# A two-layer hybrid trunk on eight cores: FFN down projections by rows of the weight between the up units, Q transfers further ahead, attention's first round inside the scan

## The chip, the cores and the metric

The kernel runs on 8 cores of one Trainium2 chip. Every core has its own engines: TensorE (PE, with its weight loads shown apart as PEld), VectorE (DVE), ScalarE (ACT), GpSimd (POOL) and SyncE (SP), which issues nearly all transfers. The time is the device time of one execution in microseconds (us), that of the slowest core. Cores 0 to 3 are die 0, cores 4 to 7 die 1. The granted clock of TensorE is given as a share of full speed.

## The reference

A stream x of 512 tokens by 1024 features (f32) goes through two layers; 256 context tokens stand ahead of it. Each layer is a mixer and then a gated FFN, each between two RMS norms, with shift, scale and gate from a conditioning vector (the modulation, a product with a weight of 1024 x 6144 for each layer).

```python
# layer 0: DeltaNet heads and attention heads from one projection
p = h @ w_in                                  # keys, values, gates | Q, gate, attention Q
o_lat = scan(forward) + scan(backward)        # gated delta rule, 4 heads of 128, chunks of 64
a_lat = rms_norm(o_lat) * w * silu(gate)
b_lat = softmax(q k^T / 8) v                  # 8 query heads, 2 key heads of 64, 768 keys
y = concat([a_lat, b_lat]) @ w_out
# layer 1: short convolution mixer
y = (gate_b * dwconv(gate_c * xt, conv_w)) @ w_out     # from h @ w_in, 3 x 1024 columns
# FFN, both layers: 2816 hidden features
a, v = split(h @ w_up)
y = (silu(dwconv(a, conv_w)) * v) @ w_down
```

dwconv is a depthwise convolution over three neighbouring tokens.

## The kernel before

**Tiling.** Each core computes the output of its own 64 tokens; with their neighbours for the convolutions it works on a window of 72 tokens (NQ). What needs all tokens, the keys, the values and the scan of DeltaNet, every core does for itself. Features lie on the 128 partitions, tokens on the free axis, so that a projection is a row of matmuls with a weight tile of 128 x 128 as the stationary operand. `mm_halves` makes two matmuls of 64 output columns of each tile; an f32 matmul is two records in the trace.

**First part, 0 to 426.6 us.** The projection of keys and values comes in units u = 0 to 4 (split in high and low halves). The window units u = 5 to 10 (Q, gate, attention Q; 1 MB each, tile `q_raw`) are issued by `window_unit` on SP. The modulation weight comes in 96 blocks of 512 KB that matter here as two kinds: blocks 0 to 39 (`mod_load`, tile `mod_blk`) are multiplied by ACT (L1204) and added up by POOL (L2003); blocks from 40 on (`pe_load`, tile `pe_blk`) go to PE (`mod_blocks`, L561). `pe_blk` has seven places. SP issues all this in an order written out by hand; a wait ahead of one transfer holds all behind it.

On PE the last window unit is followed by the modulation columns 3 and 4 (`mod_columns`, L571), `mod_blocks` 40 to 44, `key_products(11)` (L702), `mod_blocks` 45 to 47 (L879) and the first `turned_product`, with which the scan's preparation begins. Meanwhile DVE inverts the triangular matrices of the first chunks in 31 pairs of steps (L1631, L1634), "the elimination". The scan has six steps of two chunk directions; PE's part is the loop `for s in range(NT)`, DVE and ACT have loops in step with it. `oe` counts the two last outputs of the scan that DVE has taken.

Attention runs in two rounds r = 0, 1: `att_scores(r)` (L914), DVE's `largest` (L1770), `max_turned` (L925), `row_max` (L1775), `max_rows` (L933), DVE's `lowered` (copy L1781, subtraction L1786), ACT's `exponentials` (L1323), `att_out(r)` (L950), `reciprocal_sums` and `attended`. Scores and `largest` of round 0 stand in the last scan step; the rest stands behind the scan. `delta_out` makes DeltaNet's normed output on DVE (sums of squares from PE L1004, ACT square root L1331, reciprocal L1888).

**Second part, 426.6 to 713 us.** Ninety-six weight units stream through a ring of 17 places of 1 MB: 4 of w_out, 22 of up and 16 of down for layer 0, 12 and 4 of the short-conv mixer, 22 of up and 16 of down for layer 1. SP's `unit(u)` waits until PE has finished unit u - 17 (`tile_b`). An up unit is 256 output columns (two tiles) by all 1024 rows. A down unit is one output tile of 128 columns by half of the rows (11 x 128, 704 KB), so that the eight output tiles come one after the other through two accumulator banks:

```python
for t in range(KC):
    for part in range(2):
        for k in range(DOWN_K):
            mm_halves(ytile(t), ring[...][:, k * P:(k + 1) * P], mid[:, part * DOWN_K + k, :], ...)
```

Every finished tile is squared and scaled by ACT (`out_tile`, L1336 to L1343), and PE sums the squares of tile t - 1 while tile t is made. Between the stages lies a `boundary`: the last sum, a reciprocal, the residual and the next norm, some 6.6 us. Gates: `up_gates` (DVE) and `up_down` (ACT) turn the up tiles of group i (four tiles) into two tiles of `mid`, counted by `group`.

Of the kernel before, what the change touches and what calls it, by code (L numbers as in the profile page):

```python
# [60 lines left out]
DOWN_K = FC // 2  # L61
B_WOUT = 0
B_UP0 = B_WOUT + D_MODEL // UW
B_DOWN0 = B_UP0 + 2 * D_FF // UW
B_SCIN = B_DOWN0 + 2 * KC
B_SCOUT = B_SCIN + 3 * D_MODEL // UW
B_UP1 = B_SCOUT + D_MODEL // UW
B_DOWN1 = B_UP1 + 2 * D_FF // UW
B_UNITS = B_DOWN1 + 2 * KC
# [12 lines left out]
def hybrid_trunk(nc, A, out):  # L82
    ctx = ExitStack()
    with ctx:
# [37 lines left out]
        def region(name, cols, at, dt=F32):  # L122
# [38 lines left out]
                  enumerate([x_at + 4 * K, x_at + 8 * K, slot_at[2], slot_at[4], slot_at[4] + 4 * K, slot_at[0], slot_at[0] + 4 * K])]  # L161
# [9 lines left out]
        oT = view(place("oT", HEADS * NQ, F32, slot_at[1]), "p (h t) -> p h t", t=NQ)  # L171
# [30 lines left out]
        Vt = view(region("Vt", NT * P, 104), "p (n t) -> p n t", t=P)  # L202
# [6 lines left out]
                enumerate([slot_at[i] for i in (0, 2, 3, 4, 5)] + [R + K * a for a in (0, 8, 16, 24, 56, 64, 72, 80)]  # L209
                          + [slot_at[1]] + [R + K * a for a in (32, 40, 48)])]  # L210
# [146 lines left out]
        GROUPS_FFN, GROUPS_SC = FC // 2, KC // 2  # L357
# [16 lines left out]

        def scores_of(g):
            return PS[:, 2 * g * 512:(2 * g + 2) * 512].rearrange("p (b x) -> p b x", b=2)[:, :, 0:3 * 2 * NQ]
# [3 lines left out]

        IS_DOWN = [B_DOWN0 <= u < B_SCIN or u >= B_DOWN1 for u in range(B_UNITS)]

        def tiles_until(u, r=1):

            return sum(1 if d else 2 for d in IS_DOWN[:u]) + (1 if IS_DOWN[u] else r + 1)

# [12 lines left out]
        def ytile(t):  # L399

            return bank(4 + t % 2, NQ)

# [3 lines left out]
        def _(sp):  # L406
# [28 lines left out]
            def pe_load(i):  # L435
# [7 lines left out]
                elif i == MOD_PE + 5:  # L443
                    sp.wait_ge(sem("tile"), 2 * (U_SPLIT + 5))
# [51 lines left out]
            def unit(u):  # L496


                if u == 0:
                    sp.wait_ge(sem("mod_used"), N_MOD - MOD_PE)  # L500
                if u == 1:
                    sp.wait_ge(sem("XF"), 2 * NT)
                if u == 4:
                    sp.wait_ge(sem("oe"), 2)
                if u == 13:
                    sp.wait_ge(sem("on"), 2 * HEADS)
                if u == 14:
                    sp.wait_ge(sem("att_out"), 2)
                if u >= RING:
# [1714 lines left out]
```

## Time and profile before

| | us |
|---|---|
| median of 3 runs | 721.78 (719.96 to 721.87) |
| the profiled execution | 715.65 |
| its span on the slowest core (3) | 713.2 |
| spans of the other cores | 699.0 to 712.9 |
| PE busy on the core of the page | 548.9 (77%) |
| DVE, ACT, POOL busy | 303.5, 234.0, 146.7 |
| HBM read | 157.30 MB, 221 GB/s over the span |

The profile is of one execution. Its busy shares are means over parts that differ: in the first part the scan and the elimination keep DVE and PE in turn, in the second part weights stream. The stretches named here were cut at the boundaries: 446.3 to 512.6 is up of layer 0, 512.6 to 554.2 down of layer 0, 560.8 to 599.8 the short-conv input, 621.9 to 683.2 up of layer 1 and 683.2 to 707.3 down of layer 1. A wait "<- issue" is idle time for which the profile shows no releaser.

### The profile page before, as it was taken

The numbers are of one execution on the slowest core, as the hardware profiler recorded it, in microseconds if no ns is written. First come the engines' busy times: TensorE is split into PE (matmuls) and PEld (weight loads), VectorE is DVE, ScalarE is ACT, GpSimd is POOL, SyncE is SP. The second block draws the span as 40 slices with busy tenths as digits, with TensorE's granted clock in tenths as the row PEclk, the third lists the DMA queues.
The fourth block names the chain that finished last, engine by engine and source line by source line (L and its number), as shares of the span: only waits on it lengthen the run. The fifth ranks groups of instructions, "written<-read, shape, count | busy, mean of one in ns | idle before, by whom it ended". The sixth has DMA issues, their size and how long they took to land.

```text
span 712.9 us, 19878 instructions; the slowest of 8 cores (699.0 to 713.2 us)
## 1 busy us (share of the span) xinstructions
PE 548.9 (77%) x8980; PEld 490.8 (69%) x8980; DVE 303.5 (43%) x733; ACT 234.0 (33%) x496; POOL 146.7 (21%) x94
## 2 busy tenths in 40 slices
PE   1439969899965496898999967778776676687796
PEld 0117759898865375787888857778766675687786
DVE  0439445064489968975644462312200311222201
ACT  2315385885684661101112233211101210321112
POOL 1100034726643642135532200000000000000000
PEclk9968998699987786889999969889989899889999
DMA  8961736446618890043662599998999999788830
GB/s 241 337 203 45 198 127 207 119 177 196 233 60 311 250 314 30 1 136 125 215 237 85 194 321 335 331 352 312 294 322 341 342 341 323 286 266 278 279 131 19
DMA packets 30468, 158.87 MB, mean 223 GB/s; under 512 B 3760, under 2 KB 4528, under 8 KB 19504
## 3 DMA queue, kind: packets, MB, share of 16 engines
q1 hardware_dynamic: 30384, 157.61, 66.6%
q8 instruction: 70, 1.15, 0.7%
q14 instruction: 14, 0.11, 0.1%
HBM read 157.30 MB, written 0.29 MB: 221 GB/s over the span
## 4 chain that ended last, share of the span: by engine, by line
PE 55%; DVE 16%; issue 10%; DMA 8%; ACT 7%; SPq 3%; POOL 1%; DVEq 0%; POOLq 0%
PE ps L531 17%; PE ps L532 15%; DMA w_raw<-in_hyb 7%; DVE blocks_inv L1634 3%; DVE sub_prod L1631 3%; PE ps L561 3%; PE ps L820 2%; PE ps L675 2%; PE ps L843 2%; ACT blocks L1245 1%; PE ps L822 1%; PE ps L571 1%; PE ps L538 1%; PE ps L539 1%; PE ps L540 1%
## 5 line engine op out<-in xcount | busy, mean ns | idle before, releaser
L531 PE MATMUL ps<-h_win,ring 128*64 128x72 f32 x1792 | 133.0, 242 | 20.9 <-issue 14.9
L531 PEld LDWEIGHTS ps<-h_win,ring 128*64 128x64 f32 x1792 | 130.0, 152 | 23.6 <-issue 23.6
L532 PE MATMUL ps<-h_win,ring 128*64 128x72 f32 x1792 | 133.1, 242 | 16.4 <-issue 16.4
L532 PEld LDWEIGHTS ps<-h_win,ring 128*64 128x64 f32 x1792 | 129.9, 152 | 17.1 <-issue 17.1
L2003 POOL TENSOR_TENSOR mod_acc<-mod_acc,mod_blk 128x1024 f32<-128x1024 f32 x35 | 83.0, 2373 | 138.5 <-ACT mod_blk L1204 135.3
L532 PE MATMUL ps<-mid,ring 128*64 128x72 f32 x704 | 50.5, 234 | 11.8 <-issue 11.8
L532 PEld LDWEIGHTS ps<-mid,ring 128*64 128x64 f32 x704 | 48.8, 144 | 9.3 <-issue 9.3
L531 PEld LDWEIGHTS ps<-mid,ring 128*64 128x64 f32 x704 | 48.7, 144 | 7.3 <-issue 7.3
L531 PE MATMUL ps<-mid,ring 128*64 128x72 f32 x704 | 50.4, 234 | 3.8 <-issue 3.8
L1458 DVE SCALAR_TENSOR_TENSOR gate<-ps,vec,gate 128x71 f32<-128x71 f32 x88 | 21.6, 287 | 66.3 <-ACT gate L1368 65.5
L1204 ACT ACTIVATE mod_blk<-mod_blk,cvec 128x1024 f32<-128x1024 f32 x35 | 38.9, 1139 | 15.0 <-DMA mod_blk<-in_mod_w 15.0
L1917 DVE RECIPROCAL rstd_post<-rstd_post 128x72 f32<-128x72 f32 x4 | 2.4, 602 | 93.2 <-ACT rstd_post L1347 93.2
L1634 DVE TENSOR_TENSOR blocks_inv<-blocks_inv,sub_prod 128x31 f32<-128x31 f32 (+15 forms) x62 | 38.3, 618 | 2.1
L1368 ACT ACTIVATE gate<-ps,vec 128x72 f32<-128x72 f32 x44 | 11.7, 316 | 81.1 <-PE ps L532 81.1
L1339 ACT ACTIVATE squares<-ps 128x72 f32<-128x72 f32 x32 | 7.4, 230 | 93.2 <-PE ps L532 93.2
L1631 DVE TENSOR_TENSOR sub_prod<-blocks_inv,blocksT 128x31 f32<-128x31 f32 (+15 forms) x62 | 33.6, 542 | 0.9
L592 PE MATMUL ps<-mod_raw_a,cvec 128*32 128x512 f32 x64 | 13.1, 944 | 21.6 <-DMA mod_raw_a<-in_mod_w 21.6
L2023 POOL TENSOR_TENSOR dn_xt<-blocksT,const 128x512 f32<-128x512 f32 x12 | 18.3, 1533 | 52.7 <-DVE blocksT L1639 28.4
L675 PE MATMUL ps<-const,dn_small 128*128 128x128 f32 x176 | 25.9, 294 | 4.1 <-DVE S L1704 2.2
L531 PE MATMUL ps<-h_window,q_raw 128*64 128x72 f32 x192 | 16.9, 256 | 14.6 <-DMA q_raw<-in_hyb 10.4
L538 PE MATMUL ps<-h_hi,w_hi 128*128 128x512 f32 x64 | 26.5, 415 | 1.7 <-DVE conv_right L1474 1.7
L531 PEld LDWEIGHTS ps<-h_window,q_raw 128*64 128x64 f32 x192 | 15.6, 163 | 15.9 <-DMA q_raw<-in_hyb 10.7
(298 smaller groups left out, 1337.5 us busy)
## 6 DMA issues: line engine op xcount, KB each, us to landing
ring<-in_up SPq DMA_DIRECT2D x44, 1024.0 KB, 11.5
ring<-in_down SPq DMA_DIRECT2D x32, 704.0 KB, 6.0
mod_blk<-in_mod_w SPq DMA_DIRECT2D x40, 512.0 KB, 6.4
pe_blk<-in_mod_w SPq DMA_DIRECT2D x40, 512.0 KB, 6.1
ring<-in_sc_in SPq DMA_DIRECT2D x12, 1024.0 KB, 11.1
mod_raw_a<-in_mod_w SPq DMA_DIRECT2D x8, 1024.0 KB, 25.6
q_raw<-in_hyb SPq DMA_DIRECT2D x6, 1024.0 KB, 10.1
w_raw<-in_hyb SPq DMA_DIRECT2D x5, 1024.0 KB, 8.8
```

The lines of the kernel that those rows point to most:

```text
L531: mm(dst[0:H64], w[:, 0:H64], x, start=start, stop=stop)
L532: return mm(dst[H64:P], w[:, H64:P], x, start=start, stop=stop)
L538: mm(dst, hi, xh[:, k, :], start=k == 0, stop=False)
L561: n = mm(mod_bank[B32 * j:B32 * (j + 1)], cvec[:, k, :], pe_blk[pe_place(i)][:, MW * j:MW * (j + 1)], start=k == 0, stop=k == KC - 1)
L675: i = mm(bank(b, P, h * P), smallv[:, 0, n, 4 * d + h:4 * d + h + 1].to_broadcast([P, P]), C(C_TRI + d), start=True, stop=True)
L820: i = mm(bank(4 + d, P, h * P), vT[:, h, chunk(k)], C(C_NEG), start=True, stop=k < 2)
L1204: nc.scalar.activation((mod_place(i) if k else mod_acc[q % 2])[:, :], mod_place(i)[:, :], ACT.Copy, scale=cvec[:, k, 0:1]).then_inc(sem("m ...
L1458: return V.scalar_tensor_tensor(out=dst, in0=src, scalar=w, in1=dst, op0=ALU.mult, op1=ALU.add)
L1631: V.tensor_tensor(p, x[:, 0:j + 1, j:j + 1].to_broadcast(shape), f[:, j, j + 1:B32].unsqueeze(1).to_broadcast(shape), ALU.mult).then_inc(s ...
L1634: V.tensor_tensor(x[:, 0:j + 1, j + 1:B32], x[:, 0:j + 1, j + 1:B32], p, ALU.subtract).then_inc(sem("elim"), 1)
L2003: G.tensor_tensor(mod_acc[q % 2][:, :], mod_acc[q % 2][:, :], mod_place(i)[:, :], ALU.add).then_inc(sem("mod_sum"), 1)
L2023: G.tensor_tensor(dst[:, :, :].rearrange("p h (q j) -> p h q j", j=B32), a, mask, ALU.mult).then_inc(sem("ex"), 1)
```

## The change

1. **FFN.** The down weight is stored as 11 units of 256 rows by all 1024 output columns (1 MB), in one array with the up units: up group 0, then up group i followed by down unit i - 1, and the last down unit. PE's new `down_part` adds a unit's two k-rows to all eight output tiles, which stay open in banks 4 (tiles 0 to 4) and 5 (tiles 5 to 7). ACT squares and DVE scales each bank as a whole at the end, and all eight sums of squares are made in the boundary. There are 86 units in place of 96.
2. **SP's order.** The window units 6 to 10 are spread further ahead among the modulation blocks. Two places of `pe_blk` lie elsewhere, and block 45 waits for the modulation columns. The first w_out unit stands ahead of block 47, the second ahead of block 56. The ring's places are in another order, and one more unit can be issued before `oe`.
3. **Attention.** The values are turned ahead of the scan. Of round 0, scores, largest values, row maxima and lowering all stand inside the last scan step; `delta_out` is split, its reciprocal behind `lowered(1)` and the rest behind `reciprocal_sums(1)`.

```diff
@@ SP @@
-            for u in range(U_SPLIT + 1, U_G):
+            for u in range(U_SPLIT + 1, U_G + 1):
                 window_unit(u)
-            for i in range(28, 34):
+            for i in range(28, 32):
                 mod_load(i)
-            for u in range(U_G, U_WOUT - 1):
-                window_unit(u)
-            for i in range(34, MOD_PE):
+            window_unit(U_G + 1)
+            for i in range(32, 34):
+                mod_load(i)
+            window_unit(U_AQ)
+            for i in range(34, 36):
                 mod_load(i)
             window_unit(U_WOUT - 1)
-            for i in range(MOD_PE, MOD_PE + 7):
+            for i in range(36, MOD_PE):
+                mod_load(i)
+            for i in range(MOD_PE, MOD_PE + len(pe_blk)):
                 pe_load(i)
...
                 elif i == MOD_PE + 5:
-                    sp.wait_ge(sem("tile"), 2 * (U_SPLIT + 5))
+                    sp.wait_ge(sem("mod_done"), MOD_EARLY)
...
                 if u == 0:
+                    sp.wait_ge(sem("tile"), 2 * (U_AQ + 1))
+                if u == 1:
+                    sp.wait_ge(sem("Z"), z_count(1, 0, 1))
+                if u == 2:
                     sp.wait_ge(sem("mod_used"), N_MOD - MOD_PE)
-                if u == 1:
+                if u == 4:
                     sp.wait_ge(sem("XF"), 2 * NT)
-                if u == 4:
+                if u == 5:
                     sp.wait_ge(sem("oe"), 2)
...
-            for i in range(MOD_PE + 7, N_MOD):
+            unit(0)
+            for i in range(MOD_PE + len(pe_blk), MOD_PE + 2 * KC):
                 pe_load(i)
-            for u in range(B_UNITS):
+            unit(1)
+            for i in range(MOD_PE + 2 * KC, N_MOD):
+                pe_load(i)
+            for u in range(2, B_UNITS):
                 unit(u)
@@ PE, the scan and attention @@
+            values_turned()
             for d in range(2):
                 keys_turned(d)
...
                 if not more:
-                    values_turned()
+                    att_scores(0)
                 scores(k)
...
                 if not more:
                     mod_columns(len(MOD_VECS) - 1)
-                    att_scores(0)
+                    for g in range(A_KV):
+                        max_turned(0, g)
...
                 if not more:
                     for g in range(A_KV):
-                        max_turned(0, g)
+                        max_rows(0, g)
                 outputs(k + 1)
...
-            for g in range(A_KV):
-                max_rows(0, g)
+            att_scores(1)
             for h in range(HEADS):
...
-            att_scores(1)
             att_out(0)
@@ PE, the FFN @@
+            def down_part(f, i, g0):
+
+                u = down_unit(f, i)
+                unit_in(u)
+                pe.wait_ge(sem("group"), g0 + i + 1)
+                for t in range(KC):
+                    for k in range(2):
+                        n = mm_halves(ydown(t), ring[u % RING][:, k * D_MODEL + t * P:k * D_MODEL + (t + 1) * P], mid[:, 2 * i + k, :],
+                                      start=t % Y5 == 0 and i == k == 0, stop=t in (Y5 - 1, KC - 1) and i == GROUPS_FFN - 1 and k == 1)
+                    if i == GROUPS_FFN - 1 and t in (Y5 - 1, KC - 1):
+                        n.then_inc(sem("down_bank"), 1)
+                if i < GROUPS_FFN - 1:
+                    n.then_inc(sem("tile_b"), 1)
+
+            def up_down(f, g0):
                 for i in range(GROUPS_FFN):
                     bank_ready(g0 + i)
                     for part in range(2):
...
+                    if i == 1:
+                        ytile_free(2 * f + 1, 0)
+                    if i:
+                        down_part(f, i - 1, g0)
+                down_part(f, GROUPS_FFN - 1, g0)
+                boundary(2 * f + 1)
@@ ACT and DVE, the FFN @@
-                for t in range(KC):
-                    out_tile(2 * f + 1, t, u_down + 2 * t + 1, 1)
+                nc.scalar.activation(warm[:, :], eps[:, :], ACT.Sqrt)
+                for b in range(2):
+                    act.wait_ge(sem("down_bank"), 2 * f + b + 1)
+                    nc.scalar.activation(sq[:, half_tiles(b), :], ydown_half(b), ACT.Square).then_inc(sem("ysq"), 1)
...
+                for b in range(2):
+                    dve.wait_ge(sem("ysq"), y_count(2 * f + 1) + b + 1)
+                    V.tensor_tensor(yw[:, half_tiles(b), :], ydown_half(b), bc(post_w[:, 2 * f + 1, half_tiles(b)], NQ),
+                                    ALU.mult).then_inc(sem("yw"), 1)
@@ DVE, attention @@
                 intra(k)
+                if not more:
+                    for g in range(A_KV):
+                        largest(0, g)
...
+                if not more:
+                    for g in range(A_KV):
+                        row_max(0, g)
                 intra(k + 1)
...
+                if not more:
+                    for g in range(A_KV):
+                        lowered(0, g)
                 out_part(k + 1)
...
             for g in range(A_KV):
                 lowered(1, g)
+            delta_scaled()
             attended(0)
             reciprocal_sums(1)
+            delta_out()
             attended(1)
```

## Rows read from the trace of the kernel before

**Rows 1.** Spans of the cores, with mean granted TensorE clock: the slowest core.
```profile
core 3: 713.2 us, clock 0.892
```

**Rows 2.** Windows: us, busy (instructions) by engine, granted clock, DMA share, GB/s.
```profile
446.30:512.60 66.30, 50.91 (x1408) 49.62 (x1410) 15.63 (x69) 11.54 (x37) 0.00 (x0) 0.92 0.92 317
512.60:554.20 41.60, 27.00 (x738) 26.16 (x734) 0.30 (x1) 4.76 (x17) 0.00 (x0) 0.93 0.99 326
560.80:599.80 39.00, 30.23 (x770) 29.57 (x772) 7.06 (x28) 4.56 (x15) 0.00 (x0) 0.85 0.99 339
621.90:669.60 47.70, 39.09 (x1090) 38.50 (x1092) 11.18 (x45) 9.07 (x28) 0.00 (x0) 0.91 0.76 257
669.60:683.20 13.60, 10.68 (x326) 10.23 (x323) 3.55 (x14) 2.57 (x9) 0.00 (x0) 1.00 0.89 305
683.20:707.30 24.10, 23.32 (x739) 23.10 (x734) 0.30 (x1) 4.60 (x17) 0.00 (x0) 1.00 0.07 27
201.90:256.10 54.20, 32.59 (x416) 29.67 (x420) 52.31 (x92) 33.16 (x68) 27.37 (x12) 0.71 0.73 234
244.10:248.20 4.10, 4.09 (x65) 3.95 (x65) 3.88 (x12) 1.44 (x5) 0.10 (x1) 0.50 0.96 359
260.80:261.90 1.10, 1.10 (x36) 1.03 (x33) 0.25 (x1) 1.01 (x3) 1.10 (x2) 1.00 0.97 373
```

**Rows 3.** Waits in 446.3 to 669: us in total, times, longest.
```profile
PE ps L532 <- issue: 30.3, 15, 3.7
...
PE ps L531 <- issue: 21.5, 10, 3.5
```

**Rows 4.** Waits in 683.3 to 707.3.
```profile
PE ps L532 <- issue: 0.8, 1, 0.8
```

**Rows 5.** DMA queues in 446.3 to 669: packets, MB, share.
```profile
q8 instruction: 33, 0.54, 1.0%
```

**Rows 6.** Waits of the whole span, PE for the Q units.
```profile
PE ps L531 <- DMA q_raw<-in_hyb: 14.2, 2, 11.9
```

**Rows 7.** Timeline of DVE, one shape: start, us, line, operation.
```profile
224.11 0.42 DVE L1631 TENSOR_TENSOR sub_prod<-blocks_inv,blocksT 128x252 f32<-128x252 f32 x1
...
228.69 2.47 DVE L1631 TENSOR_TENSOR sub_prod<-blocks_inv,blocksT 128x252 f32<-128x252 f32 x1
```

**Rows 8.** Timeline of POOL, the sums.
```profile
228.32 12.53 POOL L2003 TENSOR_TENSOR mod_acc<-mod_acc,mod_blk 128x1024 f32<-128x1024 f32 x5 [8.64 <-ACT mod_blk L1204]
```

**Rows 9.** Chain of work, 247.5 to 270: start, us, what.
```profile
253.74 4.42 PE ps L561 x40
...
259.39 1.43 PE ps L561 x24
```

**Rows 10.** DMA issues in 209.3 to 212: size, median us to landing.
```profile
q_raw<-in_hyb SPq DMA_DIRECT2D x3, 1024.0 KB, 12.9
mod_blk<-in_mod_w SPq DMA_DIRECT2D x1, 512.0 KB, 15.1
```

**Rows 11.** Timeline of PE on core 2, with idle time before and its releaser.
```profile
249.71 0.64 PE L561 MATMUL ps<-pe_blk,cvec 128*32 128x256 f32 x8 [2.26 <-DMA pe_blk<-in_mod_w]
```

**Rows 12.** DMA issues in 254 to 256.
```profile
pe_blk<-in_mod_w SPq DMA_DIRECT2D x2, 512.0 KB, 4.8
```

**Rows 13.** Timeline of DVE around attention.
```profile
403.07 0.45 DVE L1694 TENSOR_TENSOR oT<-oT,ps 128x288 f32<-128x288 f32 x1 [2.16 <-PE ps L860]
...
404.95 1.12 DVE L1786 TENSOR_TENSOR PT<-ps,max_part 128x432 f32<-128x432 f32 x2
...
417.84 0.31 DVE L1781 COPY max_part<-ps 128x144 f32<-128x144 f32 x1 [0.43 <-PE ps L933]
```

**Rows 14.** Timeline of PE around attention.
```profile
403.91 1.11 PE L933 MATMUL ps<-const,max_of_row 72*128 72x72 f32 x8 [0.88 <-DVE max_of_row L1775]
...
407.50 3.25 PE L914 MATMUL ps<-aq,ak 64*128 64x144 f32 x24 [1.03 <-DVE PT L1786]
...
412.83 1.64 PE L950 MATMUL ps<-PT,Vt 128*64 128x144 f32 x24
```

More of the change, by code:

```diff
@@ L880, in _, with values_turned @@
             pe.wait_ge(sem("ev_a"), 2 * HEADS)
+            def values_turned():
+                pe.wait_ge(sem("M"), 2 * NT)
+                for n in range(NT):
+                    i = tr(bank(4 + n // 4, P, P * (n % 4)), av[:, n * P:(n + 1) * P], ident)
+                i.then_inc(sem("Vatr"), 1)
             for d in range(2):
@@ L896, in _ @@
             late_norm_rows(3)
-            def values_turned():
-                pe.wait_ge(sem("XF"), 2 * NT)
-                for n in range(NT):
-                    i = tr(bank(2 + n // 4, P, P * (n % 4)), av[:, n * P:(n + 1) * P], ident)
-                i.then_inc(sem("Vatr"), 1)
             def att_scores(r):
@@ L1078, in up_down @@
                     for part in range(2):
[L1079 removed]
+                        two_tiles(up_unit(f, i, part), lambda r: gbank(g0 + i, 2 * part + r), h_win,
                                   h_ready(2 * f) if i == 0 and part == 0 else None)
[L1081 to L1095 removed]
+                    if i == 1:
[4 more added lines that the diff above has]
+                boundary(2 * f + 1)
             def mix0_ready(k):
@@ L1327, in _ @@
                 nc.scalar.activation(tmp[h][:, 0:NQ], oT[:, h, :], ACT.Square).then_inc(sem("osq"), 1)
-            for g in range(A_KV):
-                exponentials(0, g)
             act.wait_ge(sem("Vatr"), 2)
@@ L1826, in _ @@
                     rope(s - 1)
-                if not more:
-                    for g in range(A_KV):
-                        largest(0, g)
                 out_part(k)
@@ L1838, in _ @@
                     late_normed(6)
+                if not more:
+                    for g in range(A_KV):
+                        lowered(0, g)
                 out_part(k + 1)
@@ L1897, in _ @@
             for g in range(A_KV):
-                row_max(0, g)
-            for g in range(A_KV):
-                lowered(0, g)
-            delta_out()
-            for g in range(A_KV):
                 largest(1, g)
@@ L2190, in lay_out @@
     for f in range(2):
-        a[f"up{f}"] = np.ascontiguousarray(pairs(units(inp["ffn_w_up"][f], KC, UW), D_FF // UW))
-        a[f"down{f}"] = units(inp["ffn_w_down"][f], DOWN_K, P)
+        up = pairs(units(inp["ffn_w_up"][f], KC, UW), D_FF // UW).reshape(GROUPS_FFN, 2, P, -1)
+        down = units(inp["ffn_w_down"][f], 2, D_MODEL)
+        parts = [up[0]]
+        for i in range(1, GROUPS_FFN):
+            parts += [up[i], down[i - 1:i]]
+        a[f"ffn{f}"] = np.concatenate(parts + [down[-1:]])
     sc = units(inp["sc_w_in"][0], KC, UW)
```

123 lines of the change are left out of this document (63 added, 60 removed).

## The prediction

> **What bounds the kernel now.** I read the spans first: the profiled execution took 715.65 us, its slowest core is core 3 with 713.2 us [rows 1], so 2.4 us lie around the span. The runs shown have a median of 721.78 us, 6.1 us above that execution; every term below is a difference inside the span, and I add their sum to both. About 0.3% (2.2 us) is what a measurement of this kernel can tell from no change.
>
> Then the streaming part, stretch by stretch [rows 2]. The reader is to see that PE is never full while DMA runs at 305 to 339 GB/s (257 in one), and that the pace per weight unit is not the same: 22 up units of layer 0 take 66.3 us, 3.01 each; 16 down units (704 KB) take 41.6 us, which is 3.78 per eleventh of the weight; 12 units of the short-conv input take 39.0, 3.25 each; the first 17 up units of layer 1 take 47.7, 2.81 each, with DMA only 76% busy. When the last transfer is done (683.2 on), the same 16 down units take 24.1 us. So PE is slowed while transfers run. By what? The waits say: not by a ring transfer (no row of PE waiting for the ring is there in 446 to 669), but by "issue", 51.8 us in 25 pieces [rows 3], against 0.8 us once in the last 24 us [rows 4]. In the same stretch the instruction queue moved 33 packets of 16 KB [rows 5]; I read the pieces as PE waiting for its next block of instructions behind weight traffic.
>
> Last the stretch from 201.9 to 256.1, since the Q transfers lie there. PE waits 14.2 us for them [rows 6], but DVE is busy 52.31 of 54.20 us [rows 2] with the elimination, whose steps stretch from 0.42 to 2.47 us while POOL sums modulation blocks [rows 7, 8]. After it PE is on the chain: modulation columns (to 253.74), five modulation blocks (40 to 44), keys, three blocks (45 to 47, to 260.82), and then the first turned product [rows 9].
>
> **The change, part by part.**
>
> **Q transfers in front.** They leave the elimination where it is: DVE has 1.9 us of slack in 54.2, and its own steps, not Q, follow each other. Price at the elimination's end: 0. What moves is PE behind it. Of the 14.2 us, 11.9 are the first wait [rows 6], so 2.3 the second, just ahead of the last Q unit; with that gone the columns end at 253.7 - 2.3 = 251.4. Behind that stop the last Q unit ran at a granted clock of 0.50, the level of 1.2 GHz, for 4.1 us; at 260.8, after unbroken work, it is 1.00, the level of 2.4 GHz [rows 2]. Without the stop it may take half, so the columns end between 249.4 and 251.4; I take 250.4.
>
> **One weight unit ahead of modulation blocks.** The change makes block 45 wait for the end of the columns (its place is now over an accumulator), and puts cos, sin and the first w_out unit (1 MB) on SP's queue between blocks 46 and 47; nothing is moved past another queue. Behind the waiting block 45 on SP stand block 46, cos, sin, w_out and all blocks from 47; PE waits for 47 before the turned product. Bytes from 45 to 47: 3 x 0.5 + 2 x 0.25 + 1.0 = 3.0 MB. The nearest row is the burst of three Q units and a modulation block, 3.5 MB, whose last landed after 15.1 us [rows 10]: 3.0 / 3.5 x 15.1 = 12.9 us. So block 47 lands at 250.4 + 12.9 = 263.3; its matmuls are eight of the 24 that take 1.43 us [rows 9], 0.5 us; the turned product starts at 263.8 instead of 260.82: **+3.0 us**. Core 2 shows such a wait already in the kernel before: PE stood 2.26 us for these blocks [rows 11]. Bounds: at the pace of two blocks alone (4.8 us [rows 12]) there is no wait, and PE gains what it was early, until POOL's first expansion of the factors behind the elimination ends; taken as one of its sums, 12.53 / 5 = 2.5 us [rows 8], that is 256.1 + 2.5 = 258.6: -2.2. With the burst's whole 15.1 us from 251.4 it is 267.0: +6.2. I take the middle because all three parts (bytes, burst, issue in order) are in the diff or a row.
>
> **Attention's first round in the scan.** DVE's two lowerings ((0.31 + 1.12) x 2 = 2.9 us [rows 13]) now precede the last output of the scan, and so do PE's maxima rows (1.1 us [rows 14]). DVE had 2.16 us idle there [rows 13]; so the last output moves by 2.9 - 2.2 + 1.1 = 1.8 us, from 403.07 + 0.45 = 403.5 to 405.3. From there PE is the chain: scores of round 1 3.25, then DeltaNet's sums (1.6, my estimate: half of the scores' 3.25, with 8 matmuls of 128 x 72 for 24 of 64 x 144), then the first round's output, 10.75 to 14.5 = 3.7 before [rows 14], then what lies from there to the second lowering (414.5 to 417.84, 3.4 us [rows 13, 14]): 405.3 + 11.95 = 417.3 for a start that was 417.84. The values' six transposes leave the last scan step for the time ahead of the scan, under 1 us of PE by the same kind of estimate, while ACT makes the factors; I count them at nothing in both places (+0.8 without that cover). Behind the lowering the exponentials and the last output are as before; DeltaNet's reciprocal and scaling now come between them on DVE. **-0.9 us**: 0.5 of that start and 0.4, by my estimate, for the maxima copies, which no longer queue behind round 0's quotient on DVE. Bounds: -2.5 if the DeltaNet part hides whole and DVE's gaps in the last scan step take all; +1.5 if the 1.8 us stay and nothing comes back.
>
> **The FFN by rows of the weight.** Matmuls, columns and bytes are the same (8 tiles by 22 rows either way), in 11 units of 1 MB for 16 of 704 KB. Removed on ACT: 16 small operations per FFN (squares and scaled copies); added: two squares over 360 and 216 columns and on DVE two products. DVE takes 0.31 us for 128 x 144 and 1.12 for two of 128 x 432 [rows 13], so about 1 us for both. They lie off PE's path, except behind the last down unit: there the second product and square (216 columns) stand where one tile's did, about +0.2, and the eight column sums, seven of which were inline, come together: as much more at the boundary as less in the stretch. Net 0 by FFN, +0.5 us at most.
> The new wait: a down unit i needs gate group i, and PE gives that group's DVE and ACT work one up group (6 us) to be done. ACT's two copies, four DVE taps, silu and the product are seven or eight small operations; DVE and ACT are busy 15.63 and 11.54 us over eleven groups [rows 2], 2.5 us a group in all, which the next pair covers; without the cover it is +1 us a group, 11 each.
> The pace is the real question. DMA-bound or fetch-bound, PE runs at the rate of the neighbourhood. Layer 0: 33 units of 1 MB; by the short-conv stretch, the only one with uniform 1 MB units and no lead from before, 3.25 each is 107.3, for 66.3 + 41.6 = 107.9: -0.6. Layer 1: before, the first 17 up units ran at 2.81 with DMA at 76%; a continuous stream at 3.25 for twelve (39.0), with the first five at some 2.5 by my estimate, since the ring is full at the boundary (12.7), gives 51.7 for 47.7: +4.0. The last 16 units took 13.6 + 24.1 = 37.7; at the quiet pace, 24.1 / 11 = 2.19 each, they would take 35.1, and I take the middle, 36.4: -1.3. The stream starts one unit further ahead, a third of a unit by my estimate: -1. Sum 1.1: **+1.1 us**. Bounds: the down units at the pace of the ups, 11 x 3.01 = 33.1 for 41.6, -8.4; layer 1's whole down part under traffic, +5.
>
> Here the Trainium skill speaks against my reading: "Runtime: NRT & Kernel Launch", "Instruction fetch mechanics", says that crossing from one 16 KiB block of instructions to the next is "mostly hidden". The packets agree in size (0.54 MB in 33 [rows 5]), the idle time does not (51.8 us [rows 3]).
>
> **Sum.** 3.0 - 0.9 + 1.1 = +3.2 us: 718.9 us for the profiled execution, and 721.78 + 3.2 = 725.0 for the median.
>
> **Rivals.**
> **A, no net change (721.8).** Block 47 lands before PE needs it or the terms cancel. For it: DMA is only 73% busy in that stretch [rows 2]; against it: the 15.1 us burst.
> **B, the other side: faster (715.5).** Interleaving ends the slow down stretch: its 3.78 per eleventh against 3.01 for ups says that tile-by-tile reading in 704 KB pieces costs something of its own, and -8.4 is what comes back, with layer 1 as before: 3.0 - 0.9 - 8.4 = -6.3. It decides (beyond 2.2 us) when a down unit of layer 0 takes under 3.4 us with the late block as priced: (41.6 - 4.3) / 11. Against it: the down stretch has DMA at 99% and 326 GB/s, the up stretch 92% and 317, so bytes bind both.
> **C, much slower (732.1).** The late block at its full bound and layer 1 under traffic all the way: 6.2 - 0.9 + 5 = +10.3.
> **D, the instruction blocks are hidden (719.3).** Then the idle time goes with the units, one wait on a transfer each: PE was idle 41.6 - 27.0 = 14.6 us in 16 down units [rows 2]; eleven leave 10.0, so 3.0 - 0.9 - 4.6 = -2.5. The page named above is the rule behind it. Against: 0.8 us for as many units once DMA is quiet [rows 4].
>
> **Chances.** Forecast 0.43, A 0.24, B 0.19, C 0.10, D 0.04. Faster by over 2.2 us: B, D and 0.04 of A, 0.27. Within: 0.16 of A and 0.09 of the forecast, 0.25. Slower: 0.34 of the forecast, C, and 0.04 of A, 0.48. The forecast's own range is 722.5 to 728.5; that for 8 in 10 reaches to B and toward C, and leaves out its outer part: 715.5 to 730.5.
>
> **What would show it.** Right: PE waits for a pe_blk transfer of some 3 us just before the turned product; DVE's elimination still ends near 256; attention's end near 425.7; 33 units of layer 0 in about 107 us with "issue" still at about 50 us; DMA busy through layer 1's first half. Wrong: no such wait; down parts in under 3 us; "issue" time that falls by a third; PE waiting for a gate group; a ring transfer that ends PE's idle time.

## The result

The changed kernel is slower. Its median is 734.14 us over four executions (729.26 to 737.54), that of the kernel before 720.87 us on the same chip, the ratio 1.0185 with a 95% interval of 1.0126 to 1.0245. A second measurement on another chip gave 1.0214 (1.0159 to 1.0269): 728.25 against 713.76 us. Forecast were 725.0 us and a range up to 730.5. The sign came out as the likeliest case said, and the loss (13.3 and 14.5 us) is more than four times the forecast of 3.2 us. In some executions of any of these kernels the cores of one die run some per cent longer at a lower granted clock; the ratios compare executions without this.

### The profile page after: what moved, and what is told of

Read it like the earlier page. It is cut to its first block, busy times and chain, and to the rows that moved or that the text cites. A ratio compares the mean times of both kernels' runs of the same rounds, so it can differ in the third digit from the quotient of the medians.

```text
span 730.3 us, 19850 instructions; the slowest of 8 cores (713.4 to 730.3 us)
## 1 busy us (share of the span) xinstructions
PE 568.1 (78%) x8980; PEld 509.7 (70%) x8980; DVE 303.7 (42%) x737; ACT 228.5 (31%) x468; POOL 146.6 (20%) x94
## 4 chain that ended last, share of the span: by engine, by line
PE 56%; DVE 14%; issue 10%; DMA 9%; ACT 7%; SPq 3%; POOL 1%; DVEq 0%; POOLq 0%
PE ps L572 18%; PE ps L573 15%; DMA w_raw<-in_hyb 7%; DVE sub_prod L1682 3%; DVE blocks_inv L1685 3%; PE ps L602 2%; PE ps L863 2%; PE ps L716 2%; PE ps L886 2%; DMA pe_blk<-in_mod_w 1%; ACT blocks L1295 1%; PE ps L865 1%; PE ps L612 1%; PE ps L579 1%; PE ps L580 1%
## 5 line engine op out<-in xcount | busy, mean ns | idle before, releaser
L572 PE MATMUL ps<-h_win,ring 128*64 128x72 f32 x1792 | 146.2, 253 | 22.2 <-issue 16.3
L573 PE MATMUL ps<-h_win,ring 128*64 128x72 f32 x1792 | 146.3, 253 | 16.4 <-issue 16.3
L572 PEld LDWEIGHTS ps<-h_win,ring 128*64 128x64 f32 x1792 | 141.7, 162 | 23.4 <-issue 23.3
L573 PEld LDWEIGHTS ps<-h_win,ring 128*64 128x64 f32 x1792 | 141.8, 162 | 18.1 <-issue 18.1
L2064 POOL TENSOR_TENSOR mod_acc<-mod_acc,mod_blk 128x1024 f32<-128x1024 f32 x35 | 83.1, 2374 | 139.5 <-ACT mod_blk L1254 136.4
L573 PE MATMUL ps<-mid,ring 128*64 128x72 f32 x704 | 54.2, 240 | 7.7 <-issue 7.7
L572 PE MATMUL ps<-mid,ring 128*64 128x72 f32 x704 | 54.3, 240 | 5.5 <-issue 5.5
L573 PEld LDWEIGHTS ps<-mid,ring 128*64 128x64 f32 x704 | 51.4, 150 | 8.8 <-issue 8.8
L1417 ACT ACTIVATE gate<-ps,vec 128x72 f32<-128x72 f32 x44 | 11.7, 317 | 146.4 <-PE ps L573 146.4
L572 PEld LDWEIGHTS ps<-mid,ring 128*64 128x64 f32 x704 | 51.5, 150 | 5.4 <-issue 5.4
L1685 DVE TENSOR_TENSOR blocks_inv<-blocks_inv,sub_prod 128x31 f32<-128x31 f32 (+15 forms) x62 | 36.3, 585 | 2.1
L602 PE MATMUL ps<-pe_blk,cvec 128*32 128x256 f32 x320 | 23.4, 414 | 9.2 <-DMA pe_blk<-in_mod_w 9.2
L716 PE MATMUL ps<-const,dn_small 128*128 128x128 f32 x176 | 26.8, 301 | 4.1 <-DVE S L1755 2.2
L716 PEld LDWEIGHTS ps<-const,dn_small 128*128 128x128 f32 x176 | 23.7, 208 | 5.2 <-DVE S L1755 2.4
```

The source lines that it names most:

```text
L572: mm(dst[0:H64], w[:, 0:H64], x, start=start, stop=stop)
L573: return mm(dst[H64:P], w[:, H64:P], x, start=start, stop=stop)
L602: n = mm(mod_bank[B32 * j:B32 * (j + 1)], cvec[:, k, :], pe_blk[pe_place(i)][:, MW * j:MW * (j + 1)], start=k == 0, stop=k == KC - 1)
L716: i = mm(bank(b, P, h * P), smallv[:, 0, n, 4 * d + h:4 * d + h + 1].to_broadcast([P, P]), C(C_TRI + d), start=True, stop=True)
L1685: V.tensor_tensor(x[:, 0:j + 1, j + 1:B32], x[:, 0:j + 1, j + 1:B32], p, ALU.subtract).then_inc(sem("elim"), 1)
L2064: G.tensor_tensor(mod_acc[q % 2][:, :], mod_acc[q % 2][:, :], mod_place(i)[:, :], ALU.add).then_inc(sem("mod_sum"), 1)
```

## The profile after

The profiled execution took 732.05 us. Its slowest core is core 2; the cores fall in two groups some 14 us apart, of which one core each is shown.

```profile
core 2: 730.3 us, clock 0.851
core 3: 715.2 us, clock 0.861
```

The chain of waits of core 2 ahead of the first turned product (start, us, what) answers to [rows 9]:

```profile
247.33 3.48 PE ps L612 x32
...
250.82 0.33 SPq L476
...
251.21 0.92 SPq L476
...
252.18 0.42 SPq L526
...
252.65 1.16 SPq L527
...
253.85 2.08 SPq L551
...
255.97 10.76 DMA pe_blk<-in_mod_w
...
266.77 1.08 PE ps L602 x8
```

The reader is to see SP's queue become part of the critical path: the modulation columns end at 250.81 (forecast 250.4), then SP issues blocks 45 and 46, cos, sin and the w_out unit in 5.2 us, and only then block 47, which lands 10.8 us later. PE stands three times for these blocks (timeline of PE, with idle time before):

```profile
257.24 0.64 PE L602 MATMUL ps<-pe_blk,cvec 128*32 128x256 f32 x8 [1.43 <-DMA pe_blk<-in_mod_w]
260.00 1.08 PE L602 MATMUL ps<-pe_blk,cvec 128*32 128x256 f32 x8 [2.12 <-DMA pe_blk<-in_mod_w]
266.77 1.08 PE L602 MATMUL ps<-pe_blk,cvec 128*32 128x256 f32 x8 [5.70 <-DMA pe_blk<-in_mod_w]
```

The windows of core 2 (us, busy by engine, granted clock, DMA share, GB/s) answer to [rows 2]. The first is layer 0's FFN, which was 446.3 to 554.2, 107.9 us; the second is the short-conv input (39.0); the third layer 1's FFN (85.4); the fourth lies around the late block; the fifth is a piece of the streaming part.

```profile
455.20:570.00 114.80, 84.09 (x2120) 82.09 (x2122) 16.43 (x71) 13.62 (x40) 0.00 (x0) 0.83 1.00 333
577.00:614.40 37.40, 32.99 (x774) 32.49 (x776) 7.06 (x28) 4.55 (x15) 0.00 (x0) 0.73 0.84 267
635.50:724.00 88.50, 77.75 (x2118) 76.85 (x2120) 15.28 (x61) 13.63 (x40) 0.00 (x0) 0.86 0.57 193
258.60:282.40 23.80, 15.56 (x140) 13.13 (x142) 6.19 (x19) 7.69 (x17) 6.64 (x6) 0.50 0.65 224
524.90:576.10 51.20, 36.62 (x933) 35.21 (x930) 9.10 (x33) 7.56 (x22) 0.00 (x0) 0.81 0.97 331
```

Three things stand in them. Layer 0's FFN is 6.9 us longer, layer 1's 3.1. Around the late block, from between blocks 45 and 46 on, the clock is at its lower level, 0.50, for 23.8 us. And for most of the time from 519 to 679 us it stands at 0.81, between its two levels, which no row of the kernel before shows.

For the comparison of kernels I read five stretches on each core's timeline and take the mean of eight cores (one profiled execution each): from the end of the elimination (DVE's second transposition) to the first turned product, from there to the scan's last output, from there to the first w_out matmul, and the streaming part with its stages. All in us.

| kernel | ratio to before (95%) | elimination to turned product | scan | to w_out | streaming part | FFN 0 | short conv | FFN 1 |
|---|---|---|---|---|---|---|---|---|
| before | 1 | 2.3 | 144.4 | 23.1 | 282.5 | 105.9 | 52.9 | 85.1 |
| changed, first profile | 1.0185 (1.0126 to 1.0245) | 8.0 | 148.7 | 19.4 | 289.7 | 112.7 | 50.8 | 87.1 |
| changed again | 1.0214 (1.0159 to 1.0269) | 7.3 | 149.2 | 18.8 | 286.3 | 111.5 | 49.9 | 86.9 |
| w_out units behind the blocks | 1.0117 (1.0084 to 1.0150) | 4.8 | 148.1 | 19.0 | 285.5 | 110.8 | 49.5 | 86.8 |
| FFN alone | 1.0135 (1.0074 to 1.0195) | 2.4 | 144.2 | 23.1 | 284.7 | 107.7 | 49.6 | 88.2 |
| SP's order and attention | 1.0116 (1.0054 to 1.0178) | 8.6 | 149.1 | 19.0 | 281.5 | 105.6 | 53.3 | 85.4 |
| attention alone | 0.9958 (0.9904 to 1.0013) | 2.3 | 147.5 | 20.6 | 280.3 | 103.7 | 52.8 | 85.5 |
| attention and Q order | 0.9940 (0.9877 to 1.0003) | 0.9 | 150.0 | 21.6 | 279.4 | 103.3 | 53.0 | 85.2 |
| the same again | 1.0014 (0.9954 to 1.0075) | 1.2 | 148.2 | 19.9 | 281.9 | 104.9 | 52.9 | 86.4 |
| down units behind the ups | 1.0130 (1.0039 to 1.0221) | 7.4 | 148.3 | 18.9 | 286.4 | 111.6 | 49.8 | 87.0 |
| blocks as before, FFN changed | 1.0113 (1.0027 to 1.0199) | 1.4 | 149.0 | 19.8 | 288.1 | 111.5 | 50.2 | 87.2 |
| twelve units ahead | none | 8.3 | 148.9 | 19.0 | 284.3 | 103.3 | 49.7 | 93.2 |
| half the bytes, FFN changed | none | 7.9 | 148.7 | 19.0 | 235.5 | 81.8 | 40.2 | 75.1 |
| half the bytes, FFN before | none | 8.1 | 148.4 | 19.3 | 232.5 | 81.3 | 40.0 | 73.3 |

The row "half the bytes, FFN changed" is the first of its two runs. "Twelve units ahead" has no ratio, because only two of its executions can be compared (729.88 and 733.60 us); the stages of its profile differ by no more than 1 us between the dies, and its windows below are read on a core that had no stretch at 0.81. Cores with such a stretch between 112 and 276 us, ahead of the streaming part, stand in the profiles of "attention and Q order" (2 cores), "the same again" (2), "blocks as before, FFN changed" (4) and "twelve units ahead" (4).

Every variant below, "FFN alone" and "attention alone" included, keeps the change's places of the ring and its waits for the first ring units. No run tells what these do by themselves.

## The experiments

**The changed kernel again.**

> The changed kernel once more, to see whether its granted clock of 0.81 for some 130 us of the streaming part (519 to 679 us) belongs to the kernel or to that execution. Theory 1 (it comes with the kernel, from what the cores do in the FFN stretches): ratio to before 1.014 to 1.022, and again a stretch of 0.81 on all cores. Theory 2 (an accident of that execution): no 0.81, ratio about 1.010.

No stretch at 0.81 in this profile; on every core the records show 1.0 and 0.50 alone, and the ratio is no smaller. So the loss does not need the 0.81: the profiled execution (725.46 us) and one other (724.80) are 11.7 and 11.0 us above the median of the kernel before. What the 0.81 was worth in the first profile is at most the 3.4 us between the two streaming parts (289.7 and 286.3). It may still be part of the median. The other two executions, of 731.04 and 732.92 us, have cores with a mean clock of 0.857 to 0.867. On this chip none of the seven executions of the kernel before had a core below 0.87, and 10 of the 18 of the changed kernel and its first three variants had one; on two other chips 26 of 38 executions of the kernel before had one too. Whether the change makes a lower clock more frequent is not shown. Core 2 of this run, layer 0's FFN and the short conv:

```profile
449.30:564.00 114.70, 81.58 (x2118) 79.52 (x2120) 16.47 (x71) 13.67 (x40) 0.00 (x0) 0.89 1.00 339
571.40:621.40 50.00, 39.00 (x1052) 38.20 (x1052) 7.32 (x28) 7.68 (x30) 0.00 (x0) 0.90 0.89 299
```

**The w_out units behind all modulation blocks.**

```diff
-            unit(0)
-            for i in range(MOD_PE + len(pe_blk), MOD_PE + 2 * KC):
-                pe_load(i)
-            unit(1)
-            for i in range(MOD_PE + 2 * KC, N_MOD):
-                pe_load(i)
-            for u in range(2, B_UNITS):
+            for i in range(MOD_PE + len(pe_blk), N_MOD):
+                pe_load(i)
+            for u in range(B_UNITS):
                 unit(u)
```

> The changed kernel with both early w_out units issued behind all modulation blocks. Theory: block 47 lands about 4 us earlier than in the changed kernel (1 MB less ahead of it), the first turned product starts 3 to 5 us earlier, and the time falls by as much: ratio to before 1.008 to 1.015 instead of 1.0185. Rival: block 45's wait for the columns sets the landing, and the first turned product moves by under 1.5 us.

The elimination is followed by the turned product after 4.8 us instead of 7.3: the megabyte ahead of block 47 costs 2.5 us, less than the 3 to 5 expected and more than the rival's 1.5. The ratio falls from 1.0214 to 1.0117, some 7 us, where the stages of the profiles add up to 4.2 us less; the two executions at a lower clock stand in the larger ratio. Part of the lateness stays, as PE's rows on core 2 show (waits ahead of blocks 45, 46 and 47):

```profile
255.92 0.64 PE L598 MATMUL ps<-pe_blk,cvec 128*32 128x256 f32 x8 [1.62 <-DMA pe_blk<-in_mod_w]
258.65 0.70 PE L598 MATMUL ps<-pe_blk,cvec 128*32 128x256 f32 x8 [2.09 <-DMA pe_blk<-in_mod_w]
261.74 1.08 PE L598 MATMUL ps<-pe_blk,cvec 128*32 128x256 f32 x8 [2.38 <-DMA pe_blk<-in_mod_w]
```

The last wait was 5.70 us, now 2.38; those of blocks 45 and 46, which come from the wait for the columns, are unchanged.

**Blocks and their places as before, all else changed.** The two places of `pe_blk` back in the Q slot, block 45 waiting for a window unit as before, w_out units behind the blocks:

```diff
-                  enumerate([..., slot_at[4] + 4 * K, R + 34 * K, R + 42 * K])]
+                  enumerate([..., slot_at[4] + 4 * K, slot_at[0], slot_at[0] + 4 * K])]
...
-                    sp.wait_ge(sem("mod_done"), MOD_EARLY)
+                    sp.wait_ge(sem("tile"), 2 * (U_SPLIT + 5))
...
```

> The changed kernel with blocks 45 on as before: their two places back in the Q slot, so no wait for the columns, and the w_out units behind all blocks. FFN, attention and Q order stay changed. Theory (terms add): the chain to the last output loses the late block and the low clock behind it, 8 to 10 us, and what stays is attention (-2.6 with these FFNs) and the FFN part (+3.8): ratio 0.998 to 1.004. Rival (the late block is only a part, the rest of the loss sits in the combination): ratio 1.006 or more.

The turned product follows after 1.4 us. So the wait of block 45 is worth 3.4 us (4.8 less 1.4) and the w_out unit 2.5, and against the 2.3 us of before the Q units further ahead gain 0.9. Four cores of this profile had their stretch at 0.81 up to here; the four others alone have 1.0 us in place of 1.4. On core 2 blocks 45 to 47 now run as one piece, with no wait shown:

```profile
263.88 1.79 PE L598 MATMUL ps<-pe_blk,cvec 128*32 128x256 f32 x24
```

But the ratio stayed at 1.0113. The expectation for the whole fell: the streaming part was 288.1 us, 5.6 above before, so that most of what was left lies there. The rival was right.

**FFN alone, and everything but the FFN.** The two halves of the change were run apart.

> Only the FFN part of the change (1 MB down units between the up units), with SP's order and attention as before. Theory 1 (the FFN part lowers the granted clock): +5 to +9 us, ratio 1.007 to 1.013, all in the streaming part, with a stretch of clock 0.81. Theory 2 (the FFN part is neutral and the loss is all in the first part): ratio 1.000 to 1.003.

> SP's order and attention as changed, the FFNs as before. Theory 1: the other half of the loss, +4 to +8 us before the streaming part (late block 47) less about 1 from attention, ratio 1.005 to 1.010, and a streaming part of 279 to 287 us with no clock of 0.81. Theory 2 (the clock follows the first part, not the FFNs): a stretch of 0.81 here too, and a ratio above 1.010.

Both lose: 1.0135 and 1.0116. Without the FFN part the loss is all ahead of the streaming part (8.6 + 149.1 + 19.0 against 2.3 + 144.4 + 23.1: +6.9); with it alone it is all in the streaming part (+2.2), with no granted clock of 0.81 in the profile. The FFN part takes 1.8 us more in layer 0 and 3.1 in layer 1, and gives 3.3 back in the short conv. The ratio of the FFN alone is larger than the +2.2 us of its profile explain (1.0135 is +9.6 us). The profile is of the fastest execution, 716.24 us, 2.5 above the kernel before; the three others that are compared took 724.67 to 725.63 us, each with cores at a mean clock of 0.861 to 0.867, which no execution of the kernel before on this chip had. So of that ratio only some 2.5 us are traced to the FFN's stages. The ratio of the other half, 1.0116, lies above the 1.005 to 1.010 expected; one of its three compared executions had such cores too.

**Attention alone, and with the Q order.** From "everything but the FFN", with SP's order of transfers up to the last modulation block as before, and then with the window units moved.

> Only attention's part, with SP's order and the FFNs as before. From the steps of the last run: the last scan step is 1.7 us longer, the time from the last output to w_out 4.4 shorter (18.7 for 23.1). Theory (the two add, and the streaming part keeps the gain): -2.7 us, ratio 0.995 to 0.998, faster than the kernel before. Rival (the turning of the values ahead of the scan delays the factors by 1 us, and the streaming part takes back the rest): ratio 0.999 to 1.002.

> Attention's part and the window units in the changed order, but block 45 and the w_out units where they were. Theory (the price of SP's order is the wait of block 45 and the unit ahead of block 47, not the Q units): the same as with attention alone within 1 us, ratio 0.994 to 0.998. Rival (the Q order itself costs, because modulation blocks 28 to 39 come later): ratio 1.001 to 1.006.

> Attention's part and the Q order once more, FFNs and blocks as before, for a better interval, beside the same runs of the kernel before. Expected as measured: 0.994, faster by 2 to 6 us, interval clear of 1.

Attention alone lengthens the scan by 3.1 us and shortens the time to w_out by 2.5: its first part is 0.6 us longer, not 0.9 shorter. The streaming part behind it was 2.2 us shorter, all of it in layer 0's FFN (103.7 for 105.9). The intervals of 0.9958 and 0.9940 both include 1, and the repeat gave 1.0014, where 0.994 and an interval clear of 1 had been expected. So these are the best versions tried, and neither is shown to be faster than the kernel before. No ratio shows a cost of the Q order: 0.9 and 1.2 us in place of 2.3 ahead of the turned product, and against attention alone a scan 0.7 to 2.5 us longer.

**Down units behind the up units.** The changed FFN with its eight open tiles and 1 MB units, but not interleaved:

```diff
                 for i in range(GROUPS_FFN):
                     ...
-                    if i:
-                        down_part(f, i - 1, g0)
-                down_part(f, GROUPS_FFN - 1, g0)
+                ytile_free(2 * f + 1, 0)
+                for i in range(GROUPS_FFN):
+                    down_part(f, i, g0)
```

> The changed kernel with its eleven down units of each FFN behind all the up units, in place of between them; eight tiles open as changed. Theory 1 (the loss in the streaming part comes from 1 MB for 704 KB in the ring, so more bytes while PE is in layer 0's FFN): as the changed kernel, layer 0's FFN 109 to 113 us, ratio 1.017 to 1.022. Theory 2 (the interleaving itself, with the gate group's wait): layer 0's FFN back at 106 us, ratio 1.010 to 1.015.

Layer 0's FFN takes 111.6 us, as with the interleaving (111.5), and as theory 1 said; the ratio, 1.0130 (1.0039 to 1.0221), was expected at 1.017 or more by theory 1 and fits theory 2, but its interval holds both. Where the down units stand makes no difference to the stage. What is left of the change there is the 1 MB units and the eight open tiles; that it is the units' bytes is argued from the runs below. Layer 0's FFN on core 1, and the waits of PE in it (in total, times, longest):

```profile
451.00:563.80 112.80, 76.54 (x2118) 74.47 (x2120) 16.49 (x71) 13.65 (x40) 0.00 (x0) 0.93 1.00 343
```

```profile
PE ps L573 <- issue: 21.9, 9, 3.2
...
PE ps L572 <- issue: 14.3, 6, 2.8
```

**Half the bytes, and twelve units ahead.**

```diff
-                sp.dma_start(ring[u % RING][:, :], src)
+                cols = KC * UW if u < RING else KC * UW // 2
+                sp.dma_start(ring[u % RING][:, 0:cols], src[:, 0:cols])
```

> The changed kernel, but from the 18th ring unit on only the first half of every unit's columns is transferred, so 4 KB of each partition's 8; all matmuls stay. Left out: half of the weights from there on, so the output is not the reference's. Theory (PE's idle time called issue is the fetch of instruction blocks behind weight traffic): that idle time in layer 0's FFN falls from 31 us to under 8 and the streaming part from 286 to under 250 us. Rival (the issue time is something in PE's own instruction stream): both stay within 5 us.

The same 16 blocks of instructions are fetched in layer 0's FFN (the instruction queue shows 16 packets with either), but PE's "issue" waits fall from 32.9 us to 7.8, and the FFN from 114.7 to 79.2 us. First the waits on core 2 of the changed kernel again, then the window and the waits of core 2 with half the bytes:

```profile
PE ps L573 <- issue: 17.9, 8, 3.2
...
PE ps L572 <- issue: 15.0, 7, 3.2
```

```profile
454.40:533.60 79.20, 71.28 (x2120) 69.79 (x2122) 16.45 (x71) 13.65 (x40) 0.00 (x0) 0.97 0.78 244
```

```profile
PE ps L574 <- issue: 3.9, 4, 1.8
PE ps L573 <- issue: 3.9, 5, 1.8
```

The waits hang on the traffic, and it is the strongest effect found in this kernel: 50.8 us of the streaming part. Of the 35.5 us that this core's layer 0 FFN got shorter, 25.1 are "issue" waits; 10.3 are PE's busy time (81.58 to 71.28), with the granted clock at 0.97 for 0.89.

That the waits are fetches of instructions the traces show more directly than the two theories ask. On core 2 of the changed kernel again, each of the 15 "issue" waits in layer 0's FFN ended 1.0 to 1.6 us after a 16 KB packet of the instruction queue had landed. The same holds for every such wait above 0.3 us on all eight cores, in the kernel before and in all variants but the one without these waits: 53 to 118 waits a trace, all ended 0.7 to 1.6 us behind a packet. These waits also carry most of layer 0's loss: in the mean core they take 26.8 us in the kernel before and 31.2 in the changed kernel again, 4.4 of the 5.6 us.

```diff
-                    sp.wait_ge(sem("tile_b"), tiles_until(u - RING))
+                    sp.wait_ge(sem("tile_b"), tiles_until(u - 12 if u != B_SCIN + 11 and u - 12 < B_UNITS else u - RING))
```

> The changed kernel, but from the 18th ring unit on SP waits for unit u - 12 in place of u - 17, so that at most 12 MB are ahead of PE, about what the kernel before had while its 704 KB units filled the ring. Theory 1 (the loss in layer 0's FFN is the larger number of bytes moved while PE is in it): layer 0's FFN falls from 111.5 to 104 to 108 us and the bytes in it from 37.3 to 34 MB or less; what is given back comes in layer 1, whole ratio 1.012 to 1.020. Theory 2 (how far ahead the ring is doesn't matter): layer 0's FFN stays within 1.5 us of 111.5.

Core 5, layer 0's and layer 1's FFN:

```profile
453.90:558.10 104.20, 78.37 (x2122) 76.41 (x2124) 16.45 (x71) 13.68 (x41) 0.00 (x0) 0.91 0.92 307
621.60:713.20 91.60, 75.28 (x2118) 74.32 (x2120) 15.28 (x61) 13.65 (x40) 0.00 (x0) 0.92 0.70 243
```

Layer 0 gets 8.2 us faster (103.3, a little below the 104 to 108 expected) and layer 1 6.3 slower. Bytes worked out as rate by time, layer 0's FFN is ordered by what moved while PE was in it: 19.3 MB (244 x 79.2) 79.2 us, 32.0 MB 104.2, 34.5 MB (before, 320 x 107.9) 107.9, 38.7 MB 112.8, 38.9 MB 114.7. From 32.0 to 38.9 MB that is 1.5 us for each MB, from 19.3 to 32.0 it is 2.0. These are single cores, and the order alone would prove little: at 320 to 343 GB/s a stage that is longer for another reason also moves more. It counts because in two of the runs, half the bytes and twelve units ahead, only the transfers were changed. The total is fixed by the weights, so a shallower ring moves most of the loss to another stage: the streaming part was 284.3 us for 286.3.

**Both FFNs with half the bytes.** To tell traffic from code:

> SP's order and attention as changed, the FFNs as before, and from the 18th ring unit on only the first half of each unit transferred. Left out: half of the weights from there on, so the output is not the reference's. Theory 1 (the loss in the streaming part comes from traffic): the streaming part is within 1.5 us of that of the changed kernel with half the bytes (235.5). Theory 2 (it is in the new FFN's own order and boundaries): it is 2.5 to 5 us shorter, 231 to 233.

> The changed kernel with half the bytes once more, on the same chip as the run before it. Left out as there. Expected: 235.5 us for the streaming part as the first time, within 1.

Layer 0's FFN is the same with either code, 81.3 and 81.2 us: its loss of 5.6 us under full traffic goes with the traffic. Layer 1's is 73.3 with the old code and 75.3 with the new, in the mean of the six cores without 0.81. One of the six:

```profile
588.90:665.30 76.40, 70.41 (x2116) 69.53 (x2118) 15.26 (x61) 13.61 (x40) 0.00 (x0) 0.96 0.39 113
```

The earlier run had 75.1 in the mean. So 1.8 to 2.0 us of layer 1 come from the new code itself, as much as its whole loss under full traffic (1.8). The streaming part with the old code, 232.5 us, was 3.0 shorter and so in theory 2's range; of layer 0 theory 1 held, of layer 1 theory 2. The second run's streaming part was 236.7 us, 1.2 above the first and so a little outside what was expected: two of its cores stood at 0.81 for 58 and 71 us, and one of them took 83.1 us for the same work:

```profile
589.50:672.60 83.10, 79.15 (x2118) 78.75 (x2120) 15.36 (x61) 13.59 (x40) 0.00 (x0) 0.82 0.35 104
```

**One matmul of 128 columns for two of 64.**

```diff
+            def mm_whole(dst, w, x, start, stop):
+                return mm(dst[0:P], w[:, 0:P], x, start=start, stop=stop)
...
-                        i = mm_halves(dst(r), wcol(u, k, r), ...)
+                        i = mm_whole(dst(r), wcol(u, k, r), ...)
...
-                        n = mm_halves(ydown(t), ...)
+                        n = mm_whole(ydown(t), ...)
```

> The changed kernel with one matmul of 128 output columns for two of 64 in the ring's tiles: half the PE instructions there, the same bytes and result. Theory (PE stops at instruction blocks): packets on the instruction queue fall from 71 to about 45, and the idle time called issue in the streaming part from 55 us to about 28, even if the matmuls themselves take longer (a full one of 128 x 72 was 0.11 us where a pair of halves was 0.07). Rival (the stops come with bytes or with unit waits, not with instructions): the idle time stays at 50 us or more.

The time was 1056.69 us. Packets on the instruction queue fell from 71 to 49, and no "issue" wait of PE is left in the FFNs, where the theory asked for half. But PE is so slow here that DMA is busy only 40% of the time (the window in the last section), so the run doesn't separate fewer instructions from less traffic; it decides nothing between the two.

## Why the prediction was wrong

- **What bounds the kernel.** Right, and now shown: PE's idle time in the streaming part is the fetch of instructions (each wait ends behind a packet) behind weight traffic (half the bytes: 32.9 to 7.8 us). Rival D fell. Its waits on transfers did not show, and under full traffic the 16 crossings of layer 0's FFN cost about 2 us each, with half of it about half a microsecond. The Trainium skill, "Runtime: NRT & Kernel Launch", "Instruction fetch mechanics", calls the cost of crossing a block "mostly hidden". This case's trace does not agree, with 32.9 us of idle time for 16 blocks.
- **Q transfers in front.** Right: the columns ended at 250.8 (250.4), and the elimination's end hardly moved (254.1 us in the mean of the cores before, 255.7 and 253.5 after).
- **The late block.** Right in place and cause, mis-sized: +3.0 forecast, +5.0 measured in the mean and 267.8 for 260.8, +7.0, between the slowest cores. On core 2 the turned product started 4.0 us later than the 263.8 worked out. The landing is 3.0 of them: 15.9 us from the end of the columns (5.2 us in which SP issues the five transfers ahead of block 47, then 10.8) for the 12.9 that were scaled from a burst by its bytes. The rest is 0.4 us of later columns and 0.6 us of block 47's matmuls, 1.08 us at the clock of 0.50 for 0.5. The bound of +6.2 scaled nothing, but kept the same burst and the same quick matmuls, and was too low too.
- **Attention.** -0.9 forecast, +0.6 measured alone and +0.5 in the whole (scan +4.8, time to w_out -4.3). From the last output to w_out -2.7 was worked out; it was -2.5 alone. The scan was the step that failed: it grew by 3.1 us alone where 1.8 were counted, and by 4.8 in the changed kernel. The low clock around the late block (0.50 for 23.8 us) was nowhere in the prediction; but the scan was as long in runs without a late block, so its share isn't settled.
- **The FFN.** +1.1 forecast, +3.8 measured (+2.2 alone, +5.6 with the blocks as before). Three terms were wrong, and the largest miss of the whole prediction is here: layer 0 at -0.6 was +5.6, because the pace of the short-conv stretch was carried over as a constant per unit, where it goes with the bytes that move meanwhile. The short conv at 0 was -3.0, the other side of the same thing. Layer 1 at +2.7 was +1.8. What one unit more at the start gave (-1 forecast) no run separates. The price of the wait for a gate group was rightly nothing: with the down units behind the ups layer 0 takes the same time.
- **Sum.** The means give 5.0 + 0.5 + 3.8 = +9.3 us against +3.2. Measured were 13.3 and 14.5 us on the medians. For the second chip the cores' spans tell most of the difference: the profiled execution is 11.7 us above the kernel before, 10.0 in the mean core and 1.7 in what the slowest core sees above the mean; the other 2.8 us come with the two executions whose cores ran at a lower mean clock (0.857 to 0.867). The prediction had no term for that, and its cause stays open. For the first chip no spans of the kernel before were kept.
- **Rivals.** B (faster by interleaving) fell: with the same units behind the ups the time is the same. A fell with the late block. C's time, 732.1 us, is the nearest to the measured 734.1, but not for its reasons: it had the late block near its size, and put the other half of the loss in layer 1, which lost 1.8 us where C counted 5.

What stays open: the scan's 1.7 us beyond attention's own 3.1, what in the new code costs layer 1 its 1.8 to 2.0 us, and why the FFN part costs 5.6 us in one combination and 2.2 in another. The bytes go the same way there: in the mean core layer 0's FFN moves 34.0 MB in the kernel before, 36.1 with the FFN alone (107.7 us) and 37.6 in the changed kernel again (111.5 us).

## What to carry to other kernels

Where SP issues by hand, price a moved transfer by the whole queue behind a wait: issue time of each, bytes of each, and the clock at which the consumer runs after its wait. Where a long unrolled stream of matmuls runs beside saturated transfers, look for waits that end behind packets of the instruction queue; here the stream's time went with the bytes that moved while it ran (1.5 to 2 us for each MB), and how far ahead the weights were fetched mostly shifted that between stages. A pace read in one stage is not a constant of the kernel; read it against the traffic of that stage.

## What the runs showed of the hardware

- Fetches of 16 KB instruction blocks cost PE about 2 us each beside 339 GB/s of weight traffic (32.9 us for 16 blocks) and 0.5 us beside 244 GB/s, with half of each unit transferred (7.8 us for 16). PE went on 0.7 to 1.6 us after the packet had landed.
- The granted clock stood at 0.81, between its levels of 1.2 and 2.4 GHz, for about 130 us on all eight cores in one execution, and for 58 and 71 us on two cores of one die in another. In all other profiles the streaming part had 1.0 and 0.50 only; five of them, that of whole matmuls among them, had 0.81 for 108 to 122 us between 112 and 276 us, on two or four cores of one die. The kernel before has none in its one profile.
- With one matmul of 128 columns in place of two of 64, PE was busy 195.84 of 200 us and the granted clock 0.51 all the same, and a matmul took 421 ns, where in the kernel before each of two overlapping halves took 242 ns, at 0.85 to 1.00 in the windows of [rows 2]:

```profile
600.00:800.00 200.00, 195.84 (x967) 194.26 (x967) 17.36 (x64) 14.45 (x46) 0.00 (x0) 0.51 0.40 148
```
